# Ten seven-product quads in both down pairs, all forms made in the first pair, and a new order in turns of two quads

## What was changed

The first down pair also takes ten quads, so that its plain units are 10 to 21 where they were 8 to 21, and it makes all five batches of forms: in its turns 2, 4, 6, 7 and 8, of which 7 and 8 hold two quads. The second pair makes none and spreads its quads differently over its turns (still two turns of two quads). In every turn of two quads, those of the last pair too, the first parts of both quads now stand ahead of the left plain unit; VectorE makes the sums of both quads ahead of the right unit's split. VectorE waits for a batch of forms to be done before it starts the next one. The diff, cut where it repeats itself:

```diff
                  ("left", 6), ("left", 7), ("right", 6), ("right", 7)]
 
 DOWN_BATCHES = DOWN_SEVENS // FORM_BATCH
-FIRST_BATCHES = DOWN_BATCHES - 1
+FIRST_BATCHES = DOWN_BATCHES
 PLAIN_TAIL = (DUNITS - 2, DUNITS - 1)
 
 DOWN_TURNS = [
-    [((), (8,)), ((), (9,)), ((), (10,)), ((0,), (11,)), ((1,), (12,)), ((), (13,)), ((2,), (14,)), ((3,), (15,)),
-     ((), (16,)), ((4,), (17,)), ((5,), (18,)), ((6, 7), (19,)), ((), PLAIN_TAIL)],
-    [((), (10,)), ((0,), (11,)), ((1,), (12,)), ((2,), (13,)), ((3,), (14,)), ((4,), (15,)), ((5, 6), (16,)),
-     ((7,), (17,)), ((8, 9), (18,)), ((), (19,)), ((), PLAIN_TAIL)],
+    [((), (10,)), ((), (11,)), ((), (12,)), ((0,), (13,)), ((1,), (14,)), ((2,), (15,)), ((3,), (16,)), ((4, 5), (17,)),
+     ((6, 7), (18,)), ((8, 9), (19,)), ((), PLAIN_TAIL)],
+    [((), (10,)), ((0,), (11,)), ((1,), (12,)), ((2,), (13,)), ((3,), (14,)), ((4,), (15,)), ((5,), (16,)),
+     ((6, 7), (17,)), ((8, 9), (18,)), ((), (19,)), ((), PLAIN_TAIL)],
 ]
 LAST_TURNS = [((), (10,)), ((0,), (11,)), ((1,), (12,)), ((2,), (13,)), ((3,), (14,)), ((4, 5), (15,)),
               ((6, 7), (16,)), ((8, 9), (17,)), ((), (18,)), ((), (19,) + PLAIN_TAIL)]
-FORM_TURN = 4
+FORM_TURNS = (2, 4, 6, 7, 8)
 
 
 def in_order(turns):
     order = []
     for quads, ks in turns:
         if len(quads) == 2:
-            order += [("first", quads[0]), ("left", ks[0]), ("first", quads[1]), ("second", quads[0]), ("right", ks[0]),
+            order += [("first", quads[0]), ("first", quads[1]), ("left", ks[0]), ("second", quads[0]), ("right", ks[0]),
                       ("second", quads[1])]
         else:
             order += [("first", q) for q in quads] + [(side, k) for side in ("left", "right") for k in ks]
...
                 quads = [pair.quads[k] for k in numbers]
                 if len(quads) == 2:
                     first_parts(quads[0])
+                    first_parts(quads[1])
                     split(left, ks[0], ks[0] + 1)
-                    first_parts(quads[1])
                     second_parts(quads[0])
                     split(right, ks[0], ks[0] + 1)
                     second_parts(quads[1])
...
                 if pair.name == "gu":
                     into = gate_up[:, 4 * pair.i, :]
                 else:
-                    act.wait_ge(form_step, FORM_STEPS * batch_number(pair.layer, "down", FIRST_BATCHES + pair.i))
+                    act.wait_ge(form_step, FORM_STEPS * batch_number(pair.layer, "down", FIRST_BATCHES))
                     into = ev[:, 0:2, :].rearrange("p h s -> p (h s)")
                 act.activation(into, SUM_A[:], ACT.Copy).then_inc(sum_copied, 1)
 
...
 
                 prior, pair = pair, plan.pairs[layer, "down", 0]
                 left, right = pair.blocks
-                gu_head(prior, ((left, 8), (right, 8), (left, 9), (right, 9)))
+                gu_head(prior, ((left, 10), (right, 10), (left, 11), (right, 11)))
                 hidden_out(layer, NGU - 2)
                 hidden_out(layer, NGU - 1)
-                for b in range(FIRST_BATCHES):
-                    turn(pair, 3 * b + 2 if b < FIRST_BATCHES - 1 else 3 * b + 1)
-                    form_high(layer, "down", b)
-                    if b < FIRST_BATCHES - 1:
-                        turn(pair, 3 * b + 3)
-                    if b < FIRST_BATCHES - 2:
-                        turn(pair, 3 * b + 4)
-                turn(pair, 3 * FIRST_BATCHES - 1)
-                turn(pair, len(pair.turns) - 1)
+                for n in range(2, len(pair.turns)):
+                    turn(pair, n)
+                    if n in FORM_TURNS:
+                        form_high(layer, "down", FORM_TURNS.index(n))
                 sum_out(pair)
 
                 pair = plan.pairs[layer, "down", 1]
...
                 turn(pair, 0)
                 squares(ffn + 1, 0)
                 squares(ffn + 1, 1)
-                made = FORM_TURN
-                for n in range(1, made + 1):
-                    turn(pair, n)
-                form_high(layer, "down", FIRST_BATCHES)
-                for n in range(made + 1, len(pair.turns) - 1):
+                for n in range(1, len(pair.turns) - 1):
                     turn(pair, n)
                 k = pair.turns[-1][1][0]
                 split(left, k, k + 1)
...
                 if len(quads) == 2:
                     first_parts(quads[0])
                     first_sum(quads[0])
+                    first_parts(quads[1])
+                    other_sums(quads[0])
                     split(left, ks[0], ks[0] + 1)
-                    other_sums(quads[0])
-                    first_parts(quads[1])
                     second_parts(quads[0])
                     first_sum(quads[1])
+                    other_sums(quads[1])
                     split(right, ks[0], ks[0] + 1)
-                    other_sums(quads[1])
                     second_parts(quads[1])
                     return
                 elif len(quads) == 1:
...
                 tiles = slice(UNIT_KT * FORM_BATCH * b, UNIT_KT * (FORM_BATCH * b + quads))
                 source = xg if name == "gu" else hidden
                 both = ev[:, 0:UNIT_KT * quads, :]
+                if name == "down" and b > 0:
+                    dve.wait_ge(forms_ready, batch_number(layer, name, b))
                 if name == "down" and b == 0:
 
                     dve.wait_ge(hidden_turned, (layer + 1) * NGU)
...
 
                 prior, pair = pair, plan.pairs[layer, "down", 0]
                 left, right = pair.blocks
-                gu_head(prior, ((left, 8), (right, 8), (left, 9), (right, 9)))
+                gu_head(prior, ((left, 10), (right, 10), (left, 11), (right, 11)))
                 hidden_low(layer, NGU - 2)
                 hidden_low(layer, NGU - 1)
-                for b in range(FIRST_BATCHES):
-                    form_sums(layer, "down", b)
-                    turn(pair, 3 * b + 2 if b < FIRST_BATCHES - 1 else 3 * b + 1)
-                    form_low(layer, "down", b)
-                    if b < FIRST_BATCHES - 1:
-                        turn(pair, 3 * b + 3)
-                    if b < FIRST_BATCHES - 2:
-                        turn(pair, 3 * b + 4)
-                turn(pair, 3 * FIRST_BATCHES - 1)
-                turn(pair, len(pair.turns) - 1)
+                for n in range(2, len(pair.turns)):
+                    if n in FORM_TURNS:
+                        form_sums(layer, "down", FORM_TURNS.index(n))
+                    turn(pair, n)
+                    if n in FORM_TURNS:
+                        form_low(layer, "down", FORM_TURNS.index(n))
                 fold(pair)
                 add_residual(pair.blocks[0], pair)
 
...
                 left, right = pair.blocks
                 turn(pair, 0)
                 add_residual(prior.blocks[1])
-                made = FORM_TURN
-                for n in range(1, made):
-                    turn(pair, n)
-                form_sums(layer, "down", FIRST_BATCHES)
-                turn(pair, made)
-                form_low(layer, "down", FIRST_BATCHES)
-                for n in range(made + 1, len(pair.turns) - 1):
+                for n in range(1, len(pair.turns) - 1):
                     turn(pair, n)
                 k = pair.turns[-1][1][0]
                 split(left, k, k + 1)
...
                 quads = [pair.quads[k] for k in numbers]
                 if len(quads) == 2:
                     first_products(quads[0])
+                    first_products(quads[1])
                     plain(left, ks[0])
-                    first_products(quads[1])
                     second_products(quads[0])
                     plain(right, ks[0])
                     second_products(quads[1])
...
 
                 pair = plan.pairs[layer, "down", 0]
                 left, right = pair.blocks
-                plain(left, 8)
+                plain(left, 10)
                 turn_hidden(layer, NGU - 2)
-                plain(right, 8)
+                plain(right, 10)
                 turn_hidden(layer, NGU - 1)
                 for n in range(1, len(pair.turns)):
                     turn(pair, n)
```

## The computation

```python
h = rmsnorm(x, norm_ffn[l])
x = x + (jax.nn.silu(h @ w_gate[l]) * (h @ w_up[l])) @ w_down[l]
```

## The kernel as it stood

| what | before |
|---|---|
| time, median of 3 runs (lowest to highest) | 2164.57 us (2163.39 to 2165.72) |
| the profiled execution: its own time, its span | 2162.62 us, 2160.8 us |
| TensorE matmul busy | 2148.7 us, 99% of the span |
| VectorE busy | 1784.4 us, 83% |
| ScalarE busy | 1237.1 us, 57% |
| VectorE busy from 855 to 960 us (the first down pair of layer 0), mean of each 15 us | 13.6 us |
| granted clock of TensorE | 0.999 of full speed |

### Profiler output for the unedited kernel

The page is one execution under the profiler, slowest core; times in us unless marked ns, Lnnn a source line. Parts: engine busy times, 40 slices in busy tenths (PEclk is TensorE's granted clock), DMA queues, the critical chain, the costliest instruction groups (busy, mean ns, idle before and its releaser), DMA issues.

```text
span 2160.8 us, 27805 instructions
## 1 busy us (share of the span) xinstructions
PE 2148.7 (99%) x10397; PEld 1791.2 (83%) x10397; DVE 1784.4 (83%) x2143; ACT 1237.1 (57%) x1714; POOL 319.6 (15%) x310
## 2 busy tenths in 40 slices
PE   9999999999999999999999999999999999999998
PEld 7888888888888888888888888888888888888886
DVE  6776676899899998898866666768999998988897
ACT  6455555666666665555544555556666666655664
POOL 0031120211221110000001311202112112100010
PEclk9999999999999999999999999999999999999999
DMA  9655545677777776667766544556777778757675
GB/s 349 205 179 175 175 158 193 208 215 222 248 209 228 233 235 208 215 215 219 248 200 203 176 168 159 177 191 205 221 232 235 216 220 250 221 186 223 217 232 185
DMA packets 135591, 456.79 MB, mean 211 GB/s; under 512 B 15520, under 2 KB 16160, under 8 KB 135072
## 3 DMA queue, kind: packets, MB, share of 16 engines
q1 hardware_dynamic: 115344, 416.40, 55.6%
q0 software_dynamic: 18816, 35.66, 10.0%
q10 hardware_dynamic: 1296, 2.94, 0.4%
HBM read 448.65 MB, written 2.10 MB: 209 GB/s over the span
## 4 chain that ended last, share of the span: by engine, by line
PE 94%; DVE 2%; ACT 1%; issue 1%; DMA 1%; POOL 0%; ACTq 0%; SPq 0%; DVEq 0%
PE bank L1856 16%; PE bank L1858 15%; PE bank L1857 15%; PE bank L1830 14%; PE bank L1868 8%; PE bank L1869 8%; PE bank L1870 8%; PE bank L1833 7%; PE bank L2034 1%; ACT whi L762 1%; DVE wlo L1186 1%; PE bank L1993 1%; DMA raw<-w_gu_dram 1%; PE bank L2016 1%; DVE raw L1201 1%
## 5 line engine op out<-in xcount | busy, mean ns | idle before, releaser
L756 ACT ACTIVATE whi<-raw 128x1024 fp32r<-128x1024 f32 x540 | 563.1, 1058 | 320.7 <-PE bank L1858 126.6
L1179 DVE TENSOR_TENSOR wlo<-raw,whi 128x1024 fp32r<-128x1024 f32 x504 | 614.6, 1233 | 122.0 <-ACT whi L756 117.8
L762 ACT ACTIVATE whi<-raw 128x1024 fp32r<-128x1024 f32 x480 | 441.6, 947 | 286.5 <-DVE raw L1201 144.7
L1186 DVE TENSOR_TENSOR wlo<-raw,whi 128x1024 fp32r<-128x1024 f32 x480 | 505.3, 1086 | 69.0 <-ACT whi L762 65.2
L1830 PE MATMUL bank<-xg,whi 128*128 128x512 f32 x1280 | 406.9, 399 | 0.4 <-DVE wlo L1435 0.4
L1856 PE MATMUL bank<-whi,xg 128*128 128x512 f32 x864 | 340.0, 393 | 0.2
L1858 PE MATMUL bank<-whi,xg 128*128 128x512 f32 x864 | 336.9, 390 | 0.0
L1857 PE MATMUL bank<-wlo,xg 128*128 128x512 f32 x864 | 336.6, 390 | 0.0
L1833 PEld LDWEIGHTS bank<-xg,wlo 128*128 128x128 f32 x1280 | 240.4, 188 | 56.9
L1833 PE MATMUL bank<-xg,wlo 128*128 128x256 f32 x1280 | 252.0, 278 | 0.0
L1830 PEld LDWEIGHTS bank<-xg,whi 128*128 128x128 f32 x1280 | 195.0, 189 | 2.6 <-DVE xg L1429 0.9
(11 more groups left out here) (161 smaller groups left out, 3056.6 us busy)
## 6 DMA issues: line engine op xcount, KB each, us to landing
raw<-w_gu_dram SPq DMA_DIRECT2D x352, 512.0 KB, 4.9
raw<-w_in_dram SPq DMA_DIRECT2D x188, 512.0 KB, 4.5
raw<-w_down_dram SPq DMA_DIRECT2D x176, 512.0 KB, 5.1
raw<-w_out_dram SPq DMA_DIRECT2D x64, 512.0 KB, 4.4
raw<-w_gu_dram POOLq DMA_DIRECT2D x84, 256.0 KB, 6.3
raw<-w_down_dram POOLq DMA_DIRECT2D x36, 256.0 KB, 4.3
swapped<-qk POOLq DMA_DIRECT2D x32, 128.0 KB, 2.7
x_t<-x_t_dram SPq DMA_DIRECT2D x8, 256.0 KB, 6.6
```

The source lines that it names most:

```text
L756: act.activation(whi[:, blk.slot(k)], raw[:, slot, half * UNIT_KT:(half + 1) * UNIT_KT, :], ACT.Copy).then_inc(hi_ready, 1)
L762: act.activation(whi[:, quad.slot(n), 0:tiles.stop - tiles.start], raw[:, quad.raw(), tiles, :], ACT.Copy).then_inc(hi_ready, 1)
L1179: dve.tensor_tensor(wlo[:, blk.slot(k)], raw[:, slot, half * UNIT_KT:(half + 1) * UNIT_KT, :], lo_bits(whi[:, blk.slot(k)]), ALU.subtract) ...
L1186: dve.tensor_tensor(wlo[:, quad.slot(n), into], raw[:, quad.raw(), tiles, :], lo_bits(whi[:, quad.slot(n), into]), ALU.subtract).then_inc( ...
```

## Measured

New time over old: 1.0037, so close to no change.

| what | before | after |
|---|---|---|
| time, median of 5 runs (lowest to highest) | 2164.57 us (2163.39 to 2166.37) | 2172.79 us (2170.1 to 2173.72) |
| the profiled execution: its span | 2160.8 us | 2170.8 us |
| ratio after to before | | 1.0037, 95% interval 1.0026 to 1.0048 |
| matmuls | 10397 | 10385 |
| VectorE busy, mean of the 15 us windows from 855 to 960 us | 13.6 us | 14.4 us |

The kernel became slower by 8.2 us in the medians. The two profiled spans differ by 10.0 us, but 1.4 of that is there before the first down pair starts, where the program is the same: the matmul behind the first transposes of that pair in layer 0 starts at 850.36 us before and at 851.77 us after. From there on the difference is 8.6 us, which agrees with the medians.

A forecast was written before the change was run, and what follows sets the result against it. TensorE was taken to bound the down pairs. Matmuls -2.7, new order -2.5 and form stalls +9.4 sum to +4.2 us, less some missed slack: 2168 us, range 2161.5 to 2173.

The forecast's parts named there:

- The matmuls: First down pair, two layers: two more quads remove 12 matmuls, saving 2.7 us at 0.227 us each.
- The new order in shared turns: Turns of two quads: both of a quad's sums come earlier, so up to 3 us can come back, counted as 2.5.
- The form stalls: First down pair, two consecutive shared turns with forms: stalls of about 1.9 and 2.8 us, 4.7 per layer, 9.4 in two.
- The lead: Start of the first shared turn with forms: VectorE 3.2 us ahead of TensorE; at the next, 2.2 ahead.
- The length of a shared turn: VectorE's work in a turn of two quads: 13.8 us, with forms 17.8, against 15.0 us for 66 matmuls.
- The other side: Before the two shared turns, VectorE's lead hides the forms: 2159.5 us; faster by over 0.2% had chance 0.15.
- the second pair gives nothing back: Second down pair: it loses its form batch, but that batch stalled nothing before; no size given.

## Looking back

### Why the prediction was right, and which term was too small

The prediction was a time of 2168 us with a range from 2161.5 to 2173, made of three terms. The direction and the mechanism held; one term was 3.8 us too small. That the measured 2172.79 us still lies inside the range is in part luck: it is 0.2 us from its end, and two of the five runs lie beyond it. Of the three chances the highest, 0.45, had gone to a time within 0.2% of before; it came out 0.37% slower, which had 0.40.

**Cause.** The main cause of the slowdown is VectorE's form work for the two batches that now fall into the turns of two quads of the first down pair. There VectorE has 18.3 us of work for 15.0 us of TensorE's, and TensorE waits: 6.6 us of gaps in each layer. With these two batches not made at all, four quads multiplying with other forms in their place and everything else as in the change, the kernel took 2160.17 us, about 12 us less, and the gaps in that pair fell to 0.9 us in each layer.

**The matmuls: right.** Two quads more in each layer remove 12 matmuls, and the counts show it (10397 to 10385). At the pace of their starts, 0.227 us, not at the 0.39 us that a row shows, that is 2.7 us; no run measured it by itself. Whoever had taken 12 x 0.39 would have counted 4.7 us.

**The new order in shared turns: right.** The forecast was 2.5 us back. On the kernel before, the order alone took the time from 2163.91 to 2161.3 us, 2.6 us (interval 0.6 to 4.5); the gaps in the traces give 2.0. It works because VectorE makes the second quad's sums ahead of the right unit's split, so that ScalarE can copy their high parts meanwhile; in the old order VectorE idled 1.18 us there. With ten quads and the old order the time was 2181.51 us, so in the changed kernel, where VectorE is the bottleneck, the order saves more than 8 us; some 3 us of that are matmuls at about half pace behind the longer gaps of the old order.

**The form stalls: right in kind, too small in size.** The forecast was 1.9 us in the first shared turn with forms and 2.8 in the second, 4.7 us for each layer and 9.4 in all; the trace shows 2.8, 3.3, another 0.4 in the shared turn behind them and 0.1 ahead of them, 6.6 us for each layer and 13.2 in all. The forecast put the stall at the plain unit; the trace shows 1.7 of the 2.8 us already at the first quad. Three things were mis-sized:

- The lead. I took VectorE to enter the first shared turn with forms 3.2 us ahead of TensorE, read from the kernel before. There the batch ahead had been made in a turn without quads, so VectorE entered the turn with one quad and forms 5.2 us ahead (at 921.45 us; TensorE at 936.84 less 45 intervals) and left it 3.2 ahead. After the change the turns ahead hold one quad each, every second one with forms, and the lead did not refill as far: VectorE entered the last turn with one quad and forms 4.4 us ahead (892.37 against 896.77 us) and the first shared turn 2.5 us (904.63 against 907.13, which is 906.90 plus one interval). That is 0.7 of the 0.9 us by which the first stall came out longer than forecast.
- The length of a shared turn, by a slip in adding up. The forecast wrote 13.8 us, and 17.8 with forms. Its own parts give more: 12.2 us for a quad with two plain units and forms, less 2.8 and 1.2 for the forms, is 8.2; twice that, less one pair of plain units (2.3), is 14.1, and 18.1 with forms. The trace shows 14.2 and 18.2 to 18.3, so the parts were right. Added up rightly they put the second stall at 3.1 us, where 3.3 was measured.
- The turns beside. The forecast put nothing at the shared turn behind and at the turn ahead, 0.5 us together. Part of that is not the forms': without the last two batches the shared turns still lost 0.2 to 0.3 us each and the turn ahead 0.1, 0.9 in each layer.

With the measured sizes the sum is -2.7 - 2.6 + 13.2 = +7.9 us, against 8.2 us measured (interval 5.6 to 10.4).

**The other side: the size about right, the condition not met.** I had named as the strongest way to a faster kernel that VectorE's lead might hide the forms, with 2159.5 us, 5.1 us less than before. The run without the last two batches gained 3.7 us (interval 1.9 to 5.8): that is about what the change would have brought if the forms cost nothing there. But the lead did not hide them, and another place did not either: with all five batches in the one-quad turns ahead of the shared ones the kernel took 2174.19 us, and successive turns started 12.26 us apart for 10.2 us of matmuls. Ten quads with the last two batches in turns without quads were not run.

**Why the second pair gives nothing back.** It lost a batch of forms, 4 us of VectorE's work, but TensorE had not waited for that batch before: its turn with forms had 12.1 us of VectorE's work (994.91 to 1007.05 us) between turns of about 8.2 (5.9 for the quad, 2.3 for the plain units), so the lead covered it. Work was moved from a pair with slack into one that had just lost its own. Each quad more costs VectorE 3.6 us (5.9 for a quad less 2.3 for two plain units) and saves TensorE 0.7.

### What to carry to other kernels

When a change trades work of the limiting engine for work of a feeder, add up both engines turn by turn, and carry the feeder's lead along: it is bounded by the buffers (here four slots: in the one-quad turn without forms ahead of the shared ones VectorE idles 0.5 us for a copy by ScalarE, which itself had waited 0.7 us for TensorE; the lead was 5.2 us at most in the turns read, and 2.1 to 2.5 at the start of the changed kernel's shared turns), a surplus of 2 to 3 us in each of several turns in a row uses it up, and what the feeder idles before or after does not help. Read a lead from a stretch with the same neighbours as the new one, not from one where the feeder had just rested. And before the order of work within a turn is undone as a suspect, see whether the feeder idles in either order: once the feeder limits, its idle time goes almost whole into the kernel's (in the first shared turn with forms the old order idles 1.45 us and takes 1.2 us longer).

### What the hardware showed unexpectedly

With ten quads and the old order, a gap of 3.84 us between two matmul starts (924.41 to 928.25 us) was followed by eleven matmuls at about half pace, 0.427 us apart instead of 0.227, a row of 0.63 us instead of 0.39; the granted clock of the windows there was 0.89 and 0.88, a mix of 2.4 and 1.2 GHz. In layer 1 the same gap was followed by five of them. Behind the longest of the changed kernel's gaps in that pair, 2.32 us, the rows stayed at 0.39 us and the granted clock at 1.00. In layer 0 the stall was thus followed by 2.2 us of lost time on top of itself. The Trainium skill, "TensorE: Matmul & The Clock Gate", section "Part 1: The HAM clock gate (the "warmup" mystery)", gives starts of 512 columns 426.7 ns apart at the lower level; the trace's 0.427 us agrees. For the upper level that section of the Trainium skill gives 215.7 ns, and here it is 226.6 ns (12.01 us for 53 intervals before the change), so the measurement is what the sums above use.

Each wait at the full clock also has a tail: the interval behind a gap is 0.30 to 0.34 us instead of 0.227, so that a wait costs about 0.1 us more than the gap itself.
